# Moving the low-half subtractions of the quadrant weight operands from VectorE to GpSimd

**Profiler page.** The page is one execution under the profiler, slowest core; times in us unless marked ns, Lnnn a source line. Parts: engine busy times, 40 slices in busy tenths (PEclk is TensorE's granted clock), DMA queues, the critical chain, the costliest instruction groups (busy, mean ns, idle before and its releaser), DMA issues.

```text
span 2825.5 us, 56028 instructions
## 1 busy us (share of the span) xinstructions
PE 2658.3 (94%) x23988; PEld 2442.6 (86%) x23988; DVE 1438.8 (51%) x2423; ACT 977.0 (35%) x1586; POOL 671.8 (24%) x477
## 2 busy tenths in 40 slices
PE   6998999999999899999989889999999997999997
PEld 5887887888889889999977888788887997999997
DVE  5657624246633646255475674333565237264364
ACT  4241043333322444243342512433333125253352
POOL 2312131223223210211222311222222331211202
PEclk8999999999999999999999999999999998999999
DMA  8110011221233223223330100122222332223232
GB/s 334 44 45 3 3 65 54 85 85 68 85 113 128 68 78 103 89 98 105 119 134 23 46 4 19 50 71 93 75 85 85 125 105 75 83 90 105 83 105 82
DMA packets 57021, 233.87 MB, mean 83 GB/s; under 512 B 6548, under 2 KB 6708, under 8 KB 55760
## 3 DMA queue, kind: packets, MB, share of 16 engines
q1 hardware_dynamic: 53808, 206.67, 21.2%
q0 software_dynamic: 2976, 23.69, 2.3%
HBM read 221.52 MB, written 8.81 MB: 82 GB/s over the span
## 4 chain that ended last, share of the span: by engine, by line
PE 81%; DVE 10%; ACT 4%; issue 3%; DMA 1%; POOL 1%; SPq 0%; ACTq 0%; DVEq 0%; POOLq 0%
PE ps_dense L977 26%; PE ps_dense L985 16%; PE ps_dense L1830 5%; PE ps_aux L977 4%; PE ps_aux L1649 4%; PE ps_dense L1602 3%; PE ps_dense L1834 3%; PE ps_aux L1367 2%; PE ps_dense L1675 1%; PE ps_aux L1602 1%; PE ps_dense L1011 1%; PE ps_aux L1353 1%; PE ps_dense L1663 1%; PE ps_aux L1319 1%; DMA arena<-in_w_early 1%
## 5 line engine op out<-in xcount | busy, mean ns | idle before, releaser
L777 POOL TENSOR_TENSOR w_low<-w_ring,w_high 128x1024 fp32r<-128x1024 f32 (+1 forms) x206 | 493.1, 2397 | 1421.7 <-ACT w_high L1985 1421.4
L1985 ACT ACTIVATE w_high<-w_ring 128x1024 fp32r<-128x1024 f32 x200 | 211.2, 1060 | 477.4 <-PE ps_dense L977 276.0
L985 PE MATMUL ps_dense<-h_high,w_high 128*128 128x320 f32 x1024 | 243.7, 319 | 12.7 <-DVE rs L2969 5.8
L977 PE MATMUL ps_dense<-z_high,w_high 128*128 128x320 f32 x1024 | 236.9, 313 | 9.8 <-ACT w_high L1985 9.8
L977 PE MATMUL ps_dense<-h_high,w_high 128*128 128x320 f32 x864 | 209.9, 325 | 37.4 <-ACT h_high L2025 30.5
L985 PE MATMUL ps_dense<-h_high,w_low 128*128 128x320 f32 x1024 | 234.7, 310 | 0.0
L985 PE MATMUL ps_dense<-h_low,w_high 128*128 128x320 f32 x1024 | 234.3, 310 | 0.0
L977 PE MATMUL ps_dense<-z_low,w_high 128*128 128x320 f32 x1024 | 233.2, 309 | 0.0
L3110 DVE SCALAR_TENSOR_TENSOR x_res<-ps_dense,mod,x_res 128x320 f32<-128x320 f32 (+2 forms) x192 | 72.6, 434 | 309.9 <-PE ps_dense L977 309.9
L977 PEld LDWEIGHTS ps_dense<-h_high,w_high 128*128 128x128 f32 x864 | 150.8, 198 | 50.0 <-issue 36.2
L977 PE MATMUL ps_dense<-h_low,w_high 128*128 128x320 f32 x864 | 188.9, 311 | 0.0
(11 more groups left out here) (529 smaller groups left out, 5492.9 us busy)
## 6 DMA issues: line engine op xcount, KB each, us to landing
w_ring<-in_w_mlp SPq DMA_DIRECT2D x128, 512.0 KB, 3.5
w_ring<-in_w_gate SPq DMA_DIRECT2D x64, 640.0 KB, 3.9
w_ring<-in_w_late SPq DMA_DIRECT2D x64, 512.0 KB, 4.7
w_ring<-in_w_in SPq DMA_DIRECT2D x48, 512.0 KB, 3.5
w_ring<-in_w_early SPq DMA_DIRECT2D x32, 512.0 KB, 3.4
w_ring<-in_w_out SPq DMA_DIRECT2D x16, 512.0 KB, 3.5
arena<-in_dft POOLq DMA_DIRECT2D x2, 2944.0 KB, 14.2
x_kept<-x_res POOLq DMA_DIRECT2D x2, 2560.0 KB, 11.5
```

Of the source, the lines that this page charges most:

```text
L777: last = g.tensor_tensor(w_low[:, n % 2, k:k + step], ring[:, slot, k:k + step, :], w_high[:, n % 2, k:k + step].bitcast(F32), ALU.subtract)
L977: last = mm(out[:, s, 0:HALF], w_[:, par_, k, :], x_[:, k, s * HALF:(s + 1) * HALF], start=first, stop=final)
L985: last = mm(out[:, s, 0:HALF], w_[:, par_, k, :], x_[:, k, s * HALF:(s + 1) * HALF], start=k == 0 and x_ is x_high and w_ is w_high, stop= ...
L1985: a(w_high[:, n % 2], ring[:, j, 0:KC, :], ACT.Copy).then_inc(w_high_in.sem, 1)
```

**Starting point.**

- median of the timed runs: 2825.84 us
- profiled execution, its own time: 2827.39 us
- span of its profile: 2825.5 us
- PE busy: 2658.3 us (94%)
- DVE busy: 1438.8 us (51%)
- ACT busy: 977.0 us (35%)
- POOL busy: 671.8 us (24%)
- chain that ended last, by engine: PE 81%, DVE 10%, ACT 4%, issue 3%

**Task.**

```python
mod = (cond @ p['w_ada'][l] + p['b_ada'][l]).reshape(cond.shape[0], 1, 6, D_MODEL)
...
h = _rmsnorm(x, p['norm_mlp_w'][l]) * (1.0 + sc_m) + sh_m
x = x + gt_m * (jnp.square(jax.nn.relu(h @ p['mlp_w1'][l])) @ p['mlp_w2'][l])
```

**Modification.** The function `operand_low` moves from VectorE's program to GpSimd's, and all seven low parts of a pair (A22 among them) are made there, in the order in which VectorE made them. The order on the other engines stays. GpSimd's `S1` gets a wait for the sum `S2`, as `S2` reads the slot that the low part of `S1` overwrites; on VectorE the order of the program saw to that.

```diff
+                def operand_low(p, name):
+                    high, low = op_slots(p, name)
+                    pool.wait_ge(*op_high(l, p, name))
+                    if name in ("S1", "S2"):
+                        pool.wait_ge(*summed(l, p, "S2" if name == "S1" else "S4"))
+                    if name == "A22":
+                        pool.wait_ge(*block_done.nth(l, pair_at(p)))
+                    src = sum_slot(name) if name[0] == "S" else raw_quadrant(p, name)
+                    ins = g.tensor_tensor(low, src, high.bitcast(F32), ALU.subtract)
+                    if name == "A22":
+                        ins.then_inc(block_done.sem, 2)
+                    else:
+                        ins.then_inc(op_low_in.sem, 1)
...
                 for g_ in range(GROUPS):
-                    for j in (*range(0 if g_ else 2 * WHOLE), *range(KC, 2 * KC)):
+                    for j in range(0 if g_ else 2 * WHOLE):
+                        low_part(l, W_MLP + j, mlp_at(j) % RING, block_high(l, g_, j))
+                    for p in range(first_pair(g_), (g_ + 1) * GROUP_PAIRS):
+                        lows = FIRST_LOWS if is_first(p) else NEXT_LOWS
+                        for name in (*lows[0:5], "A22", lows[5]):
+                            operand_low(p, name)
+                    for j in range(KC, 2 * KC):
                         low_part(l, W_MLP + j, mlp_at(j) % RING, block_high(l, g_, j))
...
             def quadrant_pair(l, p):
...
                 if not is_first(p):
                     hidden_low(l, 2 * p - 2)
-                prepare("A11")
                 if not is_first(p):
                     hidden_low(l, 2 * p - 1)
...
                 add("S3")
-                prepare("S1", "A12", "S3")
                 dve.wait_ge(*product_done(l, p, 6))
                 v.tensor_tensor(upper[:, HALF:T], lower[:, 0:HALF], q_q, ALU.add).then_inc(quad_in.sem, 1)
                 add("S4")
-                prepare("S2")
                 dve.wait_ge(*product_done(l, p, 7))
                 v.tensor_tensor(lower[:, 0:HALF], lower[:, 0:HALF], q_r, ALU.add).then_inc(quad_in.sem, 1)
-                prepare("A22", "S4")
```

More of the change, by code:

```diff
@@ L3219, in weight_sum @@
                     .then_inc(op_sum.sem, 1)
[L3221 to L3234, removed]
             def quadrant_pair(l, p):
@@ L3239, in quadrant_pair @@
                 more = (p + 1) % GROUP_PAIRS
-                def prepare(*names):
-                    for n in names if more else ():
-                        operand_low(l, p + 1, n)
                 def add(*names):
@@ L3294, in mlp_group @@
                         weight_sum(l, WHOLE, n)
-                    operand_low(l, WHOLE, "S1")
-                    operand_low(l, WHOLE, "S3")
                     hidden_low(l, 2)
-                    operand_low(l, WHOLE, "A11")
-                    operand_low(l, WHOLE, "A12")
                     weight_sum(l, WHOLE, "S4")
-                    operand_low(l, WHOLE, "S2")
                     total_low(l, 3)
@@ L3304, in mlp_group @@
                     total_low(l, 4)
-                    operand_low(l, WHOLE, "A22")
-                    operand_low(l, WHOLE, "S4")
                 for p in range(first_pair(g), (g + 1) * GROUP_PAIRS):
@@ L3317, in mlp_group @@
                             weight_sum(l, following, n)
-                        for n in FIRST_LOWS[0:4]:
-                            operand_low(l, following, n)
                         weight_sum(l, following, "S4")
-                        operand_low(l, following, "S2")
                     dve.wait_ge(*second_at(l, g, m))
@@ L3327, in mlp_group @@
                         keep_early(PACK - 1)
-                if not at_end:
-                    operand_low(l, following, "A22")
-                    operand_low(l, following, "S4")
             v.memset(cond_pad[:], 0.0)
```

**Effect.** Slower: a run takes 1.1% more time than it did.

The changed kernel took 2855.57 us (median of 4 runs, 2853.11 to 2863.26) against 2826.53 us for the kernel before (now four runs): ratio 1.0112, interval 1.009 to 1.0134. It is 29 us slower; the prediction was 2819.5 us.

A forecast was written before the change was run, and what follows sets the result against it. The prediction took TensorE as the bound in the pairs, waiting for VectorE's first partial sum. Most of that 6.9 us wait was to go, 6 to 7 us saved with GpSimd just keeping up, giving 2819.5 us, range 2813 to 2828.

The forecast's parts named there:

- what bounded the pairs: In the pairs: TensorE is the bound, its weight loads waiting 6.9 us in 15 of 28 pairs for VectorE's first partial sum.
- what the change frees: Seven subtractions, near 4.8 us a pair, leave VectorE; A11's alone brings the first sum forward 0.6 us; 6 to 7 us saved.
- GpSimd's own rate: Low parts on GpSimd: about 1.3 us each, 9.1 us a pair of some 13 us, so it keeps up on average.
- the earlier sums should bring A12's high part forward by about half a microsecond, so S2 should just be in time: GpSimd's tight place before product 2: A12, S3 and S2 take 3.9 us, to 1115.1; S2 is wanted at 1115.21.
- The other side: GpSimd at 1.7 us an operation, or A12 not earlier: S2 some 0.8 us late in 20 pairs, 2835 us; slower 0.15.

**Why the prediction was wrong.**

**The main cause.** A VectorE operation with both inputs in SBUF and a GpSimd operation that reads SBUF don't run at the same time: the later one stands still until the other has ended. In the changed kernel this makes VectorE's S3 sum 1.67 us in place of 0.69 us and GpSimd's low part of S2 1.85 us in place of 1.3 us, and TensorE's weight loads wait 1.1 to 1.6 us for that low part in 20 of 28 pairs (with six short waits of 0.25 us, 27.3 us in 26 places; the matmuls stood idle 20.5 us in those 20). With each of GpSimd's subtractions replaced by memsets of the same length, with the same waits and order, the kernel took 2822.1 us, a ratio of 0.9973 to the kernel before (the low parts are then zero, the matmuls all there); with the subtractions it is 1.0112. Each against the kernel before that was timed with it, that is 29.0 us slower with the collision and 6.8 us faster without: the collision costs about 36 us.

**Right: what bounded the pairs, and what the change frees.** The prediction said that TensorE waited 6.9 us in 15 pairs for VectorE's first partial sum, held up by the low part of A11, and that 6 to 7 us would be saved. Of those 15 waits 13 are gone from the profile after, and all of them when GpSimd reads no SBUF. That run shows the saving too: 5.8 us in the twenty distances between neighbouring pairs of a group (product 2 to product 2), 7 us in the median.

**Right: GpSimd's own rate.** The prediction took 1.3 us an operation from a 128x512 add and said that S2, the third in a row behind A12, would just be in time. Alone an operation takes 1.29 us, and with memsets of that length S2 is ready 1.2 us ahead of its use. But the subtractions keep that rate only while VectorE doesn't read two inputs from SBUF.

**Wrong: the durations were carried over as if the engines were independent.** The step "the earlier sums should bring A12's high part forward by about half a microsecond, so S2 should just be in time" failed. S3's sum did start half a microsecond earlier, but GpSimd's low part of S1 stopped it for 1.0 us, so it ended half a microsecond later, and by ScalarE's order (S3's high part, a ReLU, A12's high part) this went straight to A12: its high part was ready 3.5 us ahead of TensorE's need in place of 4.0 us before, and of the 4.5 us that were forecast. S2's low part then lost 0.56 us itself, so that A12, S3 and S2 took 4.45 us in place of 3.9. That is 0.95 us too late where 0.6 us were to spare, and TensorE stood idle 1.0 us there. The term at fault is the price of the collision, which the prediction put at nothing: about 1.5 us a pair on this path. That the sum is the link was shown by moving one wait, so that GpSimd starts S1 only after VectorE's S3 sum: the sum was back at 0.685 us and the kernel at 2838.4 us (ratio 1.0029) with the same work and order. The rest of the loss stayed, as other operations collide then (S4's sum took 1.61 us).

**The other side was named, with half of the mechanism.** The prediction gave 2835 us to a GpSimd that slows to 1.7 us beside a busy VectorE, or to an A12 that does not come earlier, and a chance of 0.15 to a slower kernel. Both happened: 1.85 us for the low part of S2, and A12 half a microsecond late. But either was priced alone, and the reason for the second, VectorE held up by GpSimd, wasn't seen, though VectorE's sums feed everything else in the pair. Two waits of some 2 us, at the first pair of each layer, come of it as well: VectorE's 128x1280 subtractions there took 2.6 us in place of 1.49, and with the memsets these waits are gone.

**What the profile before showed.** The collision was there before the change, outside the pairs. At the head of each layer's MLP, VectorE's 128x1280 operations took 3.7 us where GpSimd's 128x1024 subtraction was already running and 1.49 us elsewhere (layer 0; the first row is two of GpSimd's operations, of 2.97 and 3.50 us):

```profile
978.19 6.58 POOL L777 TENSOR_TENSOR w_low<-w_ring,w_high 128x1024 fp32r<-128x1024 f32 x2 [18.99 <-ACT w_high L1985]
...
978.81 3.71 DVE L3172 TENSOR_TENSOR bout<-par,bout 128x1280 f32<-128x1280 f32 x1
982.44 3.68 DVE L3176 TENSOR_TENSOR par<-h_high,h_low 128x1280 f32<-128x1280 f32 x1
986.16 1.49 DVE L3172 TENSOR_TENSOR bout<-par,bout 128x1280 f32<-128x1280 f32 x1
```

On GpSimd 29 of its 198 operations of 128x1024 took 2.6 to 3.5 us, the others some 2.4 us. Their mean hides this; the longest operation of a group, beside its median, shows it. The Trainium skill's page "SBUF — State Buffer", section "Who interferes with whom", states it outright: "A DVE instruction with two SBUF inputs contends with a GpSimd instruction that reads SBUF, not with one that only writes it". By that rule, every weight sum and every remainder of this kernel can block or be blocked, and the adds from PSUM can't. The runs agree on each count: 0.69 to 1.67 us for the sums, 0.49 us unchanged for the adds from PSUM, and, in the kernel before with useless work added on GpSimd, 3003.5 us with subtractions (ratio 1.0605) and 2826.6 us with memsets (0.9994).

**Two rivals fell.** That S2 stands too far back in GpSimd's queue is only where the delay comes due: with S2 ahead of S3 its waits fell to 0.2 us, the time to 2838.2 us (ratio 1.0028), and the delay of S3's sum turned up at ScalarE's ReLU, for which the weight loads waited 5.3 us in 8 places. That the ring slots are released later has no visible price by itself: with the memsets VectorE's sums still wait for DMA (14.2 us in 14 places; 4.5 us in 4 before), in a kernel that is faster than the one before.

**What to carry to other kernels.**

Before you move an elementwise operation from VectorE to GpSimd, list what VectorE does in the same stretch. Operations with both inputs in SBUF don't overlap with one that reads SBUF on GpSimd; here the move took 0.69 us off VectorE and put up to 1.3 us of blocking in its place, at a moment that nobody had chosen. VectorE's adds from PSUM, and GpSimd's memsets, were free of this. Look in the profile before for operations far above the median of their group. If the move must be, a wait can be worth more than an early start: GpSimd begun later, behind the sum that others need, gave back some 20 of 29 us here.

**What the runs showed of the hardware.**

- The two engines take turns to the end of an operation, either way: 1.3 us of GpSimd make VectorE's 0.69 us operation 1.67 to 1.8 us long, VectorE's 0.8 us operation makes GpSimd's 1.3 us one 1.86 us long. Where they alternated back to back, one 128x512 operation of each took 1.73 us (median of 74), against 0.69 and 1.29 us alone.
- A VectorE add with one of its inputs in PSUM is not held up: 0.47 to 0.49 us in the middle of a GpSimd subtraction, as ever.
- The blocked engine is booked as busy in the profile: VectorE's busy time fell by 60 us where 135 us of work had left it. In this profile a collision shows as a stretched duration, not as a wait, and no releaser is named for it.
- 9.6 us of memsets (three memsets at each of seven places in a pair) beside a VectorE that is busy most of the time left its operations at 0.68 to 0.69 us.
